# Weights of the later layers loaded two units a transfer, on one semaphore a pair

**Trace summary.** One profiled execution on the slowest core, in us unless ns is written; L12 is line 12 of the kernel. 1 busy time (PEld: TensorE's weight loads), 2 busy tenths in 40 slices (PEclk: granted clock), 3 DMA queues, 4 the chain that ended last, 5 costly groups with the idle time before them and its releaser, 6 DMA issues.

```text
span 863.3 us, 9558 instructions; the slowest of 8 cores (854.8 to 863.3 us)
## 1 busy us (share of the span) xinstructions
PE 814.3 (94%) x3583; PEld 648.2 (75%) x3583; DVE 559.4 (65%) x698; ACT 467.6 (54%) x636; POOL 7.9 (1%) x23
## 2 busy tenths in 40 slices
PE   6999999999999999979999989999999987989985
PEld 5888888888888888858888877888788766666642
DVE  5474444444442222258488688999898888689876
ACT  5442222222232222234646668888796678787755
POOL 0000000000000000010000010000000000000000
PEclk9999999999999999989999999999999998999999
DMA  8423333333333333222547677999999999989993
GB/s 226 157 89 101 99 100 94 99 93 99 93 91 108 93 104 98 97 84 84 163 159 183 227 237 252 332 333 328 341 324 340 323 341 319 341 287 315 343 316 108
DMA packets 50798, 170.94 MB, mean 198 GB/s; under 512 B 5432, under 2 KB 8760, under 8 KB 50752
## 3 DMA queue, kind: packets, MB, share of 16 engines
q1 hardware_dynamic: 50752, 170.33, 61.4%
HBM read 170.05 MB, written 0.26 MB: 197 GB/s over the span
## 4 chain that ended last, share of the span: by engine, by line
PE 76%; DMA 11%; DVE 7%; ACT 4%; issue 1%; DVEq 0%; SPq 0%; ACTq 0%
PE ps L1554 69%; DMA deep<-stream 9%; DMA raw<-stream 2%; DVE w_lo L1040 2%; DVE tail_lo L1040 2%; PE ps L1560 2%; PE ps L1849 1%; PE ps L1678 1%; ACT w_hi L638 1%; PE ps L1667 1%; ACT tail_hi L638 1%; DVE xt L1363 1%; DMA raw<-gate_up 1%; PE ps L1867 0%; ACT L925 0%
## 5 line engine op out<-in xcount | busy, mean ns | idle before, releaser
L1040 DVE TENSOR_TENSOR w_lo<-raw,w_hi 128x1024 fp32r<-128x1024 f32 (+1 forms) x98 | 115.7, 1201 | 84.7 <-ACT w_hi L638 84.4
L1554 PE MATMUL ps<-x_hi,w_hi 128*128 128x512 f32 x392 | 154.0, 393 | 8.0 <-DVE x_lo L1067 8.0
L1554 PE MATMUL ps<-x_hi,w_lo 128*128 128x512 f32 x392 | 153.4, 391 | 0.0
L1554 PE MATMUL ps<-x_lo,w_hi 128*128 128x512 f32 x392 | 153.3, 391 | 0.0
L638 ACT ACTIVATE w_hi<-raw 128x1024 fp32r<-128x1024 f32 (+1 forms) x98 | 98.9, 1034 | 76.1 <-PE ps L1554 71.7
L1040 DVE TENSOR_TENSOR w_lo<-deep,w_hi 128x1024 fp32r<-128x1024 f32 x100 | 119.9, 1221 | 19.2 <-ACT w_hi L638 18.7
L638 ACT ACTIVATE w_hi<-deep 128x1024 fp32r<-128x1024 f32 x100 | 103.5, 1056 | 27.5 <-DMA deep<-stream 21.8
L1554 PEld LDWEIGHTS ps<-x_hi,w_hi 128*128 128x128 f32 x392 | 74.1, 189 | 23.8 <-issue 8.7
L1554 PEld LDWEIGHTS ps<-x_lo,w_hi 128*128 128x128 f32 x392 | 74.2, 189 | 15.6
L1554 PEld LDWEIGHTS ps<-x_hi,w_lo 128*128 128x128 f32 x392 | 74.2, 189 | 15.2
L1120 DVE TENSOR_TENSOR tb<-ps,rs 128x512 f32<-128x512 f32 x22 | 15.2, 690 | 84.2 <-PE ps L1554 84.2
(11 more groups left out here) (266 smaller groups left out, 1329.2 us busy)
## 6 DMA issues: line engine op xcount, KB each, us to landing
deep<-stream SPq DMA_DIRECT2D x164, 512.0 KB, 17.6
raw<-stream SPq DMA_DIRECT2D x85, 512.0 KB, 11.0
raw<-gate_up SPq DMA_DIRECT2D x41, 512.0 KB, 4.5
raw<-down SPq DMA_DIRECT2D x16, 512.0 KB, 3.7
raw<-down SPq DMA_DIRECT2D x8, 384.0 KB, 3.2
gains<-gains_in SPq DMA_DIRECT2D x5, 512.0 KB, 10.7
x<-x_t SPq DMA_DIRECT2D x8, 256.0 KB, 6.9
raw<-gate_up SPq DMA_DIRECT2D x8, 192.0 KB, 6.4
```

What stands on the lines that cost most here:

```text
L1040: dve.tensor_tensor(lo[:, at, cols], src[:, cols], hi[:, at, cols].bitcast(F32), ALU.subtract).then_inc(lo_split, 1)
L1554: ins = pe.matmul(dst, lhs, rhs, start=start and n == 0, stop=stop and n == 2)
```

**Old kernel.**

| What | Value |
|---|---|
| Measured time | 869.74 us (868.44 to 871.1, 3 runs) |
| Span of the profiled execution, slowest core | 863.3 us (cores 854.8 to 863.3) |
| PE busy | 814.3 us (94%) |
| DVE busy | 559.4 us (65%) |
| ACT busy | 467.6 us (54%) |
| Read from HBM | 170.05 MB |
| `deep<-stream` | 164 transfers of 512.0 KB, 17.6 us to landing |
| `raw<-stream` | 85 transfers of 512.0 KB, 11.0 us to landing |
| Share of the chain that ended last | PE 76%, DMA 11%, DVE 7%, ACT 4% |

**Computes.**

```python
D_MODEL, SEQ, DEPTH, D_FF = 1024, 512, 2, 2816

def swiglu(h, w_gate, w_up, w_down):
    return (jax.nn.silu(h @ w_gate) * (h @ w_up)) @ w_down

def reference(x, norm_g, ffn_w_gate, ffn_w_up, ffn_w_down, ...):
    for i in range(DEPTH):
        g = norm_g[i]
        kind, j = i % N_MIXERS, i // N_MIXERS
        f1 = swiglu(rmsnorm(x, g[0]), ffn_w_gate[i, 0], ffn_w_up[i, 0], ffn_w_down[i, 0])
        x = x + 0.5 * rmsnorm(f1, g[1])
        hm = rmsnorm(x, g[2])
        if kind == 0:
            y = mlstm_mixer(hm, a_w_in[j], ..., a_w_out[j])
        elif kind == 1:
            y = swa_mixer(hm, b_w_in[j], b_sinks[j], b_w_out[j])
...
        x = x + rmsnorm(y, g[3])
        f2 = swiglu(rmsnorm(x, g[4]), ffn_w_gate[i, 1], ffn_w_up[i, 1], ffn_w_down[i, 1])
        x = x + 0.5 * rmsnorm(f2, g[5])
    return x
```

**Modification.** From `B_DEEP` on, two neighbouring units are loaded by one transfer of 1 MB into two neighbouring slots of one buffer. The pair has one semaphore, so 8 in place of 16, and both slots must be free before the transfer is issued. The last four units of the first round go into `raw` in the order second pair, first pair. The start of the kernel and the mLSTM's own units are loaded as before.

```diff
-        deep_landed = [sem(f"deep_landed{r}") for r in range(DEEP)]
+        deep_landed = [sem(f"deep_landed{r}") for r in range(DEEP // PAIR)]
...
-            return deep[r // RING][:, r % RING, :], deep_landed[r], 16 * ((u - B_DEEP) // DEEP + 1)
+            return deep[r // RING][:, r % RING, :], deep_landed[r // PAIR], 16 * ((u - B_DEEP) // DEEP + 1)
...
             def load_unit(u, src):
 
-
-
                 slot, landed, _ = slot_of(u)
-                if u < B_DEEP + DEEP - RING:
-                    if u >= B_DEEP + RING:
-                        sp.wait_ge(o_input_hi if u < B_DEEP + 2 * RING else o_input_lo, 1)
-                        sp.wait_ge(unit_used, B_M + M_V1 + (u - B_DEEP) % RING + 1)
-                    elif u >= B_DEEP:
+                sp.wait_ge(lo_split, u - RING + 1)
+                sp.dma_start(slot[:, 0:src.shape[-1]], src).then_inc(landed, 16)
+
+            def load_pair(u):
+
+                r = (u - B_DEEP) % DEEP
+                room, n = divmod(r, RING)
+                for v in range(u, u + PAIR):
+                    if v >= B_DEEP + DEEP:
+                        if v - DEEP in WHOLE:
+                            sp.wait_ge(unit_used, v - DEEP + 1)
+                        else:
+                            sp.wait_ge(lo_split, splits_to(v - DEEP))
+                    elif room == RING - 1:
+                        sp.wait_ge(lo_split, B_DEEP - (B_DEEP - 1 - (v - B_DEEP)) % RING)
+                    elif room:
+                        sp.wait_ge(o_input_hi if room == 1 else o_input_lo, 1)
+                        sp.wait_ge(unit_used, B_M + M_V1 + (v - B_DEEP) % RING + 1)
+                    else:
                         sp.wait_ge(xt_kept, 1)
-                    else:
-                        sp.wait_ge(lo_split, u - RING + 1)
-                elif u < B_DEEP + DEEP:
-
-                    sp.wait_ge(lo_split, B_DEEP - (B_DEEP - 1 - (u - B_DEEP)) % RING)
-                elif u - DEEP in WHOLE:
-                    sp.wait_ge(unit_used, u - DEEP + 1)
-                else:
-                    sp.wait_ge(lo_split, splits_to(u - DEEP))
-                sp.dma_start(slot[:, 0:src.shape[-1]], src).then_inc(landed, 16)
+                sp.dma_start(deep[room][:, n:n + PAIR, :], stream[u - B_M:u - B_M + PAIR].rearrange("u p c -> p u c")).then_inc(
+                    deep_landed[r // PAIR], 16)
...
-            for u in range(B_M, B_END):
+            for u in range(B_M, B_DEEP):
                 if u == B_M + M_V1:
-                    for v in range(B_DEEP, B_DEEP + RING):
-                        load_unit(v, stream[v - B_M])
-                for n in range(RING):
-
-
-                    if u == (B_M + M_V1 + 2 * RING + n if n < 2 else B_F[0] - 1):
-                        for v in (B_DEEP + RING + n, B_DEEP + 2 * RING + n):
-                            load_unit(v, stream[v - B_M])
+                    load_pair(B_DEEP)
+                    load_pair(B_DEEP + PAIR)
+                for n, at in ((0, B_M + M_V1 + 2 * RING + 1), (PAIR, B_DEEP - 1)):
+
+                    if u == at:
+                        load_pair(B_DEEP + RING + n)
+                        load_pair(B_DEEP + 2 * RING + n)
...
+                load_unit(u, stream[u - B_M])
+            load_pair(B_DEEP + 3 * RING + PAIR)
+            load_pair(B_DEEP + 3 * RING)
+            for u in range(B_DEEP + DEEP, B_END, PAIR):
...
+                load_pair(u)
```

More of the change, by code:

```diff
@@ L62 @@
 DEEP = 16
+PAIR = 2
 TAIL = 8
@@ L552, in _ @@
                     load_gain(1)
-                if u == B_F[1] + FFN_UNITS // 2:
+                load_unit(u, stream[u - B_M])
+            load_pair(B_DEEP + 3 * RING + PAIR)
+            load_pair(B_DEEP + 3 * RING)
+            for u in range(B_DEEP + DEEP, B_END, PAIR):
+                if B_F[1] + FFN_UNITS // 2 in (u, u + 1):
                     load_gain(2)
-                if u == B_W + W_OUT:
+                if B_W + W_OUT in (u, u + 1):
                     load_gain(3)
-                if u == B_F[2] + FFN_UNITS // 2:
+                if B_F[2] + FFN_UNITS // 2 in (u, u + 1):
                     load_gain(4)
[L559 to L563, removed]
+                load_pair(u)
             for h in range(2):
```

**Outcome.** Slower: a run takes 0.51% more time than it did.

The changed kernel takes 874.88 us (median of 4 runs, 874.39 to 876.9) against 869.51 us for the kernel before (median of 4): the ratio is 1.0051, with a 95% interval from 1.0026 to 1.0075. It is slower, by some 5 us.

The account below looks back on a forecast made before the run. The prediction took the kernel to be bound by its weight stream behind the mLSTM. About +1 us at the restart and +1 us at the end, less 0 to 1 us from fewer completions, gave +1.5 us: 871.3 us, range 865 to 878.

Parts of the forecast that it names:

- What bounds the kernel: Behind the mLSTM, most of the last 310 us: bound by the weight stream, mean 333 GB/s from 545 to 765 us.
- That larger transfers and fewer completions buy little: Saturated stretch: rate limited by bytes, so halving transfers buys little; fewer completions save 0 to 1 us.
- A request one split late at the restart between 750 and 800 us, put at 1 us: Where the stream restarts after full slots: a pair's request comes one split, 1.2 us, later; about +1 us.
- That pairs matter nowhere else: In the saturated stretch, neither waiting for two free slots nor landing together matters; only restart and end were given costs.
- The landings, put at another 1 us at the end: Behind the chain's last landing: two units landing together put up to one more VectorE split there; about +1 us.
- The sum: Whole kernel: +1 us at the restart, +1 us at the end, less 0 to 1 us for completions, so +1.5 us.
- the likeliest case: Whole kernel: time stays within 0.3% of before, chance 0.42.

**Why the prediction had the direction right and the size and the place partly wrong.**

**The main cause: requests in pairs.** With 512 KB transfers and a semaphore for each slot, and only the rule that a request waits until both slots of a pair are free, the kernel took 876.25 us against 872.07 us, a ratio of 1.0050 (1.0032 to 1.0068); the whole change measured 1.0051 (1.0026 to 1.0075). As the mean over the eight cores it was 869.5 us against 866.1 us, 3.4 us more (2.4 to 4.4). It works like a shorter ring: the kernel before with 14 slots in place of 16, asked for one by one, measured 1.0066 (1.0051 to 1.0082), no less than 16 slots asked for two at a time.

**The smaller part: landings in pairs.** With requests one by one and only one semaphore for two neighbouring slots, the mean over the eight cores was 862.6 us against 861.0 us: 1.6 us more (1.1 to 2.2), from executions whose cores all had a granted clock above 0.965. 3.4 and 1.6 make 5.0 us of the 5.4 measured for the whole.

**What bounds the kernel.** The prediction said that behind the mLSTM the stream of weights sets the pace, at 333 GB/s and with all engines of DMA busy from 545 to 765 us. The pace of the stream held (329 to 330 GB/s from 545 to 745 us after the change), and the share of DMA in the chain that ended last rose from 11% to 19%.

**That larger transfers and fewer completions buy little.** This held. Putting two 512 KB transfers in place of each 1 MB one, with everything else as changed, gave 1.0061 (1.0036 to 1.0085), no better than 1.0051. On one chip the stream moved 65.59 MB from 545 to 745 us in 1 MB transfers and 65.52 MB in 512 KB ones. The 328 GB/s of the trace after against 333 before look like a cost of the change. But a kernel that still asks for single units of 512 KB showed 329 on the chip on which paired requests showed 328, and one of that kind 332 on another chip, so neither the pairs nor the size make this difference. The Trainium skill's page "DMA: Bandwidth & Descriptors" gives, under Bandwidth, the rule to batch DMAs to 1 MiB or more for at least 75% of the peak, from transfers issued by GpSimd with the other core of the pair idle. The trace doesn't bear it out here, where eight cores stream and the median transfer takes 18.4 us from issue to landing (4.2 us for a 512 KB transfer between 60 and 400 us): 512 KB transfers run at the same 328 GB/s. Under Anatomy of one DMA, for the GpSimd path, the same page calls the write of the semaphore essentially free, and the trace of these transfers, issued by SyncE, agrees: half as many small packets (1017 against 1992) left the rate where it was.

**A request one split late at the restart between 750 and 800 us, put at 1 us.** For the late requests by themselves this held. Only the requests of the last 72 of the 216 units in pairs, put into the kernel before, cost a ratio of 1.0014 (1.0003 to 1.0026), 1.2 us. The trace of the kernel after has the sign of it: around the attention SyncE's queue on core 1 stood still for 7.8 us where it had stood for 3.4 us, and from 750 to 790 us the DMA share on cores 0 to 3 was 0.82 in place of 0.97. With only the late requests in pairs it was 0.94, so most of the gap in the kernel after needs the rest of the change as well.

**That pairs matter nowhere else.** This is the step that failed. The prediction counted requests only at that restart, since in the saturated stretch they don't matter. Paired requests everywhere cost 1.0050 and those of the last 72 units 1.0014, so 2 to 3 us come from the first 144 units; and with the last 72 of the changed kernel one by one, 1.0028 (1.0015 to 1.0041) was left, for the first 144 units' requests and landings. The saturated stretch itself isn't where they are lost: from 545 to 745 us all of these kernels moved 65.5 to 65.8 MB. What the prediction passed over is the time before it, when the stream isn't yet saturated and the slots decide how far it runs ahead. By 545 us the kernels with pairs from the start had loaded 0.4 to 0.7 MB less than the kernel on their chip that asked for these units singly, 1.3 to 2.2 us at 328 GB/s, and the kernel with 14 slots 1.0 MB less. At the same full rate it stays missing: at 745 us they were 0.3 to 0.8 MB behind. The first four requests into `raw`, which leave some 5 us later than before (core 1: at 513.14 us in place of 507.70 us), don't explain it: with those undone as well as the last 72, the ratio was 1.0032 (1.0017 to 1.0048).

**The landings, put at another 1 us at the end.** The size was near (1.6 us were measured), the place isn't shown. The reason given was that two units that land together are split one behind the other behind the last landing, and in the profile after VectorE does have two splits (2.36 us) there in place of one. But with joint landings alone the stream also had wider gaps from 750 to 790 us, a DMA share of 0.92 to 0.93 in place of 0.97, so a part of the cost may lie there.

**The sum.** +1.5 us was forecast, within 0.3%; +5.4 us were measured. 874.88 us lie inside the range of 865 to 878 because the range was wide, not because the sum held a term for what happened: the likeliest case was the wrong one, the requests were put at 1 us where they cost 3.4, and the landings at 1 where they cost 1.6.

**What stays open.** That the part of the first 144 units is lost before 545 us is read from one execution of each kernel, whose cores differ by 0.5 MB and more; no run isolates it, and paired requests in the first 144 units alone, on the kernel before, weren't tried. The costs of requests and landings were measured on different chips, and that of the landings is clear only in the mean over the cores: in the slowest core, which is the metric, the medians of 867.7 and 866.1 us aren't clear of the noise. The intervals of the single runs are 0.1 to 0.2% wide on each side, so the split into late and early parts is rough.

**What to carry to other kernels.**

A ring of slots filled by a stream that will be saturated is a reserve, and its worth is counted in slots that can be requested at once: here 16 slots asked for two at a time did little better than 14 asked for one by one. It counts when the consumer stalls, and it counts while the stream isn't yet saturated, as a full rate later can't bring back what wasn't loaded then. Before merging transfers, look at the time from issue to landing; where it is many times that of a transfer on an idle queue (18.4 us against 4.2 us here), larger transfers may bring nothing. When an idle gap moves or a rate differs between two traces, check the same number in a third kernel on the same chip before giving it a cause.

**What the runs showed that was not expected.**

The full rate of the stream differs between chips more than between these kernels: 328 GB/s for 512 KB and for 1 MB transfers on one chip, 332 GB/s for a kernel with 512 KB transfers on another. Two slots of 16 are worth 0.66%, although the DMA engines are busy for all of the 200 us from 545 to 745 us in both kernels; the kernel with 14 slots was already 1.0 MB behind when that stretch began. And taking semaphores together, so that each unit waits for its neighbour to land, cost only 1.6 us, even though ScalarE waits for the stream dozens of times.
